# An HGRN2/short-conv encoder on eight cores: the second output quarter, the memory norm and the PSUM ring are reordered

## What was changed

In `period`, the sum of squares of the second half (`sumsq(1)`) stands before `d_f(e, 1)` or `drain(n, 1)`, `start_state` stands after the copies `e_i`, and the memory's load is issued inside period NU-1. The second quarter of an output tile goes from drain position 2 (after `outer(m, 0)`) to position 1 (before it). The memory norm's four parts are hung two quarters earlier in layer 1 and four to six quarters earlier in layer 0, with the norm's root in F10. The last output tile after the recurrence takes all 8 banks from a reset ring. In `xa_stage`, the sums of the last tile's norm stand between key projection and fold, and the engines of `xa_vw`'s copies are swapped.

```diff
--- before.py
+++ after.py
@@ -595,11 +595,11 @@
 
     TM = [(Bp[8 + c // 2][:, (c % 2) * 256:(c % 2) * 256 + 256], ("B", 8 + c // 2)) for c in range(8)]
 
-    def mem_parts(l):
+    def mem_parts(l, at):
         mn = Norm(lambda c: memf[:, c, :], "g_mem%d" % l, MEM, lambda c: ("F", c // 2),
-                  lambda c: memn[:, c, :], lambda c: ("F", 4 + c // 4), 9, TM)
-        return {(2, 3): lambda: mn.squares(range(8)), (3, 0): lambda: mn.sums(),
-                (3, 1): lambda: mn.apply(range(4)), (3, 2): lambda: mn.apply(range(4, 8))}
+                  lambda c: memn[:, c, :], lambda c: ("F", 4 + c // 4), 10, TM)
+        return {at[0]: lambda: mn.squares(range(8)), at[1]: lambda: mn.sums(),
+                at[2]: lambda: mn.apply(range(4)), at[3]: lambda: mn.apply(range(4, 8))}
 
     def copy_out(k, out, src, scale, reads, writes):
         if k % 2 == 0:
@@ -646,17 +646,17 @@
                     psb[pb][:], lhsT=vT[:, 2 * h + dd, mc * 128:(mc + 1) * 128], rhs=slot[:, 2 * h + dd, :],
                     start=(dd == 0), stop=(dd == 1)),
                     reads=[stok, ("B", 8 + h)], writes=[("ps", pb)])
-            copy_out(j, VW[:, j, p * 512:(p + 1) * 512], psb[pb][:], 1.0, [("ps", pb)], w_tok(j))
+            copy_out(j + 1, VW[:, j, p * 512:(p + 1) * 512], psb[pb][:], 1.0, [("ps", pb)], w_tok(j))
             if j % 2 == 1:
                 yield
 
     def xa_stage(take, free, g_next):
         S_BANKS, T_BANKS, O_BANKS = [0, 1, 2, 3], [4, 5], [6, 7]
-        ps_state["ring"] = list(range(8))
         scale = 1.0 / 16.0
         for p in range(2):
             xa_chan(*take(), p, kT, lambda d0: [("F", 6 + d0 // 4)], scale, 1)
             free()
+        flush(1)
         for p in range(2):
             xa_fold(*take(), p)
             free()
@@ -733,7 +733,7 @@
                 scores(k, vw)
                 if vw is not None:
                     free()
-            if 1 <= k < 6:
+            if 1 <= k < 5:
                 ps_state["ring"] = T_BANKS
                 flush(1)
             if 2 <= k < 4:
@@ -1034,13 +1034,14 @@
                 sumsq(0)
             if m is not None:
                 powers(m)
+            if m == NU - 1:
+                xa_mem(seq)
             if d is not None:
                 d_i(d, 0)
             if b is not None:
                 close(b, 0)
             if m is not None:
                 queries(m)
-                start_state(m)
             if b is not None:
                 square(1)
             if d is not None:
@@ -1048,6 +1049,8 @@
                 logs(d)
                 d_i(d, 1)
                 e_i(d, 1)
+            if m is not None:
+                start_state(m)
             if e is not None:
                 p1 = units[e][0]
                 if p1 not in wts:
@@ -1064,14 +1067,14 @@
                 finish(b, 0)
             if d is not None:
                 scan(d, 0)
+            if b is not None:
+                sumsq(1)
             if e is not None:
                 d_f(e, 1)
             else:
                 drain(n, 1)
             if n == -1:
                 flush()
-            if b is not None:
-                sumsq(1)
             if m is not None:
                 outer(m, 0)
             if b is not None:
@@ -1128,25 +1131,23 @@
         tail = {}
 
         def drain(n, pos):
-            if n < NU - 2 or pos not in (0, 2, 3, 5):
+            if n < NU - 2 or pos not in (0, 1, 3, 5):
                 return
             if not tail:
                 held = (take(), take())
                 spec = lambda tt: norm_x(g_next, tt, (8, 9, 8, 10)[tt], (TH3, TH2, TH3, TB)[tt])
-                tail["out"] = OutNorm(held, 8, spec, extra=mem_parts(l))
-            tail["out"].quarter(n - NU + 2, (0, 2, 3, 5).index(pos))
+                tail["out"] = OutNorm(held, 8, spec, extra=mem_parts(l, ((2, 1), (2, 2), (2, 3), (3, 0))))
+            tail["out"].quarter(n - NU + 2, (0, 1, 3, 5).index(pos))
 
         for n in range(-2, NU + 1):
             period(n)
             if n == NU - 2:
                 free(2)
-            if n == NU - 1:
-                xa_mem(seq)
+        ps_state["ring"], ps_state["n"] = [3, 4, 5, 6, 7, 0, 1, 2], 0
         for q in range(4):
             tail["out"].quarter(NT - 1, q)
         tail["out"].close()
         free(2)
-        ps_state["ring"] = list(range(8))
 
     steps = []
     outs = []
@@ -1288,7 +1289,7 @@
                             extra = {}
                             if conv:
                                 xa_mem(seq)
-                                extra = mem_parts(l)
+                                extra = mem_parts(l, ((1, 1), (1, 3), (2, 1), (2, 2)))
                             pair = (take(), take())
                             late = 10 if conv else 7
                             o = OutNorm(pair, nkc, lambda tt: norm_x(g, tt, (8, 9, 8, late)[tt], (TG, TB)[tt % 2]),
```

## What the kernel has to compute

```python
for i in range(DEPTH):                          # DEPTH = 2
    h = rmsnorm(x, norm_mix[i])
    y = short_conv_mixer(h, ...) if i % 2 == 0 else hgrn2_mixer(h, ...)
    x = x + y                                   # y = (mixed) @ w_out
    h = rmsnorm(x, norm_xattn[i])
    x = x + memory_cross_attn(h, rmsnorm(mem, norm_mem[i]), ...)
    h = rmsnorm(x, norm_ffn[i])
    x = x + swiglu(h, ffn_w_in[i], ffn_w_out[i])
return rmsnorm(x, final_norm)

# hgrn2, per chunk and head: o_inter + o_intra, with
o_inter = (q * exp(b)) @ state
new_state = exp(b_last) * state + (k * exp(b_last - b)).T @ v
# cross-attention: softmax(q k^T / 16) v, then @ w_o
```

## Where the time went without the edit

| | |
|---|---|
| median of 3 runs | 3819.69 us (3817.59 to 3933.59) |
| profiled execution | 3819.86 us; span of its slowest core 3818.2 us, granted clock 0.991 |
| spans of the 8 cores | 3810.4 to 3818.2 us |
| busy share of the span | PE 96%, DVE 47%, ACT 36%, POOL 14% |
| chain that ended last | PE 81%, DVE 8%, ACT 5%, issue 4% |

### Its profile

The page is one execution under the profiler, slowest core; times in us unless marked ns, Lnnn a source line. Parts: engine busy times, 40 slices in busy tenths (PEclk is TensorE's granted clock), DMA queues, the critical chain, the costliest instruction groups (busy, mean ns, idle before and its releaser), DMA issues.

```text
span 3818.2 us, 54223 instructions; the slowest of 8 cores (3810.4 to 3818.2 us)
## 1 busy us (share of the span) xinstructions
PE 3647.2 (96%) x18832; PEld 1769.8 (46%) x18832; DVE 1798.3 (47%) x2716; ACT 1386.5 (36%) x2431; POOL 524.5 (14%) x696
## 2 busy tenths in 40 slices
PE   6999999999998999999989999999999989999998
PEld 2445444444554544444434444444455545444443
DVE  4554522226777653313365644223277775523225
ACT  3235410115776462010342354110267754520104
POOL 0002100000443120000111021000014431200002
PEclk9999999999999999999999999999999999999999
DMA  5326021211121511221364340121212116011212
GB/s 123 56 45 100 1 45 34 43 35 34 23 41 30 95 26 23 38 40 34 94 193 65 65 70 12 36 42 34 45 23 44 25 34 111 1 34 34 45 34 89
DMA packets 59130, 190.32 MB, mean 50 GB/s; under 512 B 2928, under 2 KB 23536, under 8 KB 42992
## 3 DMA queue, kind: packets, MB, share of 16 engines
q0 software_dynamic: 34496, 142.62, 22.0%
q1 hardware_dynamic: 24368, 44.23, 3.6%
HBM read 312.67 MB, written 16.78 MB: 86 GB/s over the span
## 4 chain that ended last, share of the span: by engine, by line
PE 81%; DVE 8%; ACT 5%; issue 4%; POOL 1%; DMA 1%; DVEq 0%; SPq 0%; ACTq 0%; POOLq 0%
PE ps L558 32%; PE ps L479 12%; PE ps L433 7%; PE ps L504 7%; PE ps L719 5%; PE ps L674 5%; PE ps L797 5%; PE ps L364 2%; PE ps L619 2%; DVE hT_sb L383 2%; DVE F_sb L853 1%; ACT L886 1%; ACT F_sb L886 1%; ACT B_sb L356 1%; PE ps L634 1%
## 5 line engine op out<-in xcount | busy, mean ns | idle before, releaser
L558 PE MATMUL ps<-hT_sb,slot 128*128 128x512 bf16 x5632 | 1218.2, 379 | 0.0
L558 PEld LDWEIGHTS ps<-hT_sb,slot 128*128 128x128 bf16 x5632 | 551.1, 98 | 664.5
L564 ACT ACTIVATE F_sb<-ps 128x512 f32<-128x512 f32 x352 | 210.3, 597 | 1410.6 <-PE ps L558 1398.0
L566 DVE TENSOR_TENSOR aT_sb<-ps,F_sb 128x512 bf16<-128x512 f32 x352 | 243.1, 692 | 944.7 <-PE ps L558 929.7
L479 PE MATMUL ps<-aT_sb,slot 128*128 128x512 bf16 x2048 | 443.3, 379 | 0.0
L433 PE MATMUL ps<-aT_sb,slot 128*128 128x512 bf16 x1792 | 400.8, 382 | 2.7 <-DVE B_sb L841 2.7
L797 PE MATMUL ps<-hT_sb,slot 128*128 128x512 bf16 x1536 | 359.7, 379 | 36.7 <-ACT F_sb L809 22.7
L1313 POOL DMA_DIRECT2D slot<-wp x140 | 82.2, 588 | 2168.4 <-PE ps L558 1218.9
L504 PE MATMUL ps<-hT_sb,slot 128*128 128x512 bf16 x1536 | 348.0, 386 | 23.2 <-DVE hT_sb L383 11.3
L479 PEld LDWEIGHTS ps<-aT_sb,slot 128*128 128x128 bf16 x2048 | 200.4, 98 | 241.6
L483 DVE TENSOR_TENSOR xT_sb<-ps,xT_sb 128x512 f32<-128x512 f32 x256 | 177.2, 692 | 264.3 <-PE ps L479 264.3
(11 more groups left out here) (122 smaller groups left out, 3358.1 us busy)
## 6 DMA issues: line engine op xcount, KB each, us to landing
slot<-wp POOLq DMA_DIRECT2D x124, 1024.0 KB, 9.1
xT_sb<-xT SPq DMA_DIRECT2D x7, 2048.0 KB, 16.8
outT<-xT_sb SPq DMA_DIRECT2D x7, 2048.0 KB, 7.4
slot<-wp POOLq DMA_DIRECT2D x16, 768.0 KB, 9.9
F_sb<-memT SPq DMA_DIRECT2D x4, 1024.0 KB, 13.0
xT_sb<-xT SPq DMA_DIRECT2D x8, 256.0 KB, 5.6
hT_sb<-xT SPq DMA_DIRECT2D x1, 2048.0 KB, 13.1
F_sb<-xT SPq DMA_DIRECT2D x1, 2048.0 KB, 22.4
```

The costliest lines, as they stand in the source:

```text
L558: P.pe(lambda e, kc=kc, pb=pb, co=co, ts=ts: e.matmul(psb[pb][:], lhsT=slot[:, kc, co:co + 128], rhs=hT[:, kc, ts], start=(kc == 0), stop= ...
L564: P.act(lambda e, pa=pa, fs=fs: e.activation(out=Fp[fs], in_=psb[pa][:], func=AF.Silu), reads=[("ps", pa)], writes=[("F", fs)])
L566: P.dve(lambda e, pbk=pbk, fs=fs, lc=lc, ts=ts: e.tensor_tensor(out=aT[:, lc, ts], in0=psb[pbk][:], in1=Fp[fs], op=ALU.mult), reads=[("ps" ...
```

## Expected

TensorE, busy 96% of the span, bounds the kernel; idle-time gains of 3.8, 4.5 and 3.4 us make 11.7 us per sequence, 23 us for two, the full periods' 0 to 5 us being offset: 3798 us, between 3784 and 3812 us.

## Measured

The change takes the kernel from 3819.26 us to 3791.81 us (medians of 4 runs each). The profiled execution's slowest core spans 3790.9 us, against 3818.2 us before.

What follows compares the result with a forecast made beforehand.

Steps and rivals of the forecast that it cites:

- full periods: The 14 full periods of a sequence: almost nothing won, 0 to 5 us in all.
- last periods of the recurrence and entrance of layer 1's cross-attention: Mixer's last periods win 3.8 us; waits of key projection and fold behind the mixer win 4.5 us, per sequence.
- layer 0's entrance: Layer 0's waits of 2.4 and 1.0 us at key projection and fold both go: 3.4 us per sequence.
- as much off for waits that only move: Deduction equal to the full periods' 0 to 5 us, for waits such as the second half's finish or ScalarE's fold copies.
- the frame: Whole kernel: TensorE bounds it, no matmul is added or removed, so only its small idle time can be won.
- a quarter of the output projection (16 matmuls), put in front of the recurrence's outer products: Last periods: about 3.5 us of matmuls run in the outer products' 4.1 us wait for ScalarE's copy; 3.8 us won.
- the wait of 1.9 us for the finished first read-out: Mixer's last periods: this wait stays or grows a little, since VectorE's queue sets it.
- layer 1's entrance: Behind the mixer: key projection's 3.5 us and fold's 1.0 us waits go, by other banks, earlier memory norm and norm's sums.
- the same work stays between them: Full periods, VectorE from powers to finish: unchanged work, so TensorE only arrives sooner and waits longer; almost nothing won.
- squares ahead of ScalarE's copies: ScalarE's queue: root and memory's squares delay copies, 4 us in each of four stages; with drain gains lost, about 3830 us.

Runs made afterwards that it cites:

- The period edits: Kernel before with two edits alone: second half's sum of squares before the forget-gate projection, start of the state after the value copies; 3812.4 us, ratio 0.9982.

## Review

### Why the prediction was right, and where it was wrong

The time, 3791.1 us, lies inside the forecast of 3784 to 3812 us around 3798 us, and the kernel is faster, as forecast. That the sum came so near is in part luck: one term was 14 us too large, and the others together were 18 us too small.

**The main cause.** TensorE sets the time, and the change removes idle time of TensorE; the largest piece is at the entrance of layer 0's cross-attention, 11.6 of 27.3 us in the traces. There the memory norm's last four operations (2.24 us on VectorE) no longer stand just ahead of the projection of the memory to keys, and the sums of squares of the last tile's norm fill the wait ahead of the fold of the keys into the query weights. The stretch from the output projection to the third score block went from 94.27 and 92.50 us to 87.75 and 87.37 us. With the cross-attention edits alone on the kernel before (layer 0's earlier memory norm, the sums ahead of the fold, the swapped copies), the time was 3804.2 us, 14.6 us less; with the memory norm's earlier places alone, 3810.3 us, 8.3 us less. The next piece is the recurrence's full periods: 7.7 us in the traces, and 7.5 us there with the one moved sum of squares alone (8.5 us in the time).

| term | forecast, both sequences | traces |
|---|---|---|
| last periods of the recurrence and entrance of layer 1's cross-attention | -16.6 us | -2.5 us |
| layer 0's entrance | -6.8 us | -11.6 us |
| layer 0 behind it | none | -4.4 us |
| full periods | 0 to -5 us, and as much off for waits that only move | -7.7 us |

**Right: the frame and layer 0.** TensorE's busy time stayed (3647.2 and 3647.1 us), and in the sum only idle time was won. In layer 0 both waits forecast to go, 2.4 and 1.0 us, went. The term was still too small: it left out the waits of the memory norm's sums (0.87 us in sequence 0) and the clock. Behind the 2.40 us wait the granted clock was 0.50 of full speed, which is 1.2 GHz, and the key projection took 8.81 instead of 7.15 us. Also left out was the stretch behind, where the wait in the value product fell from 2.65 to 1.62 us (0.66 + 0.96 us).

**Wrong: a quarter of the output projection (16 matmuls), put in front of the recurrence's outer products, wins 3.8 us per sequence.** The step that failed was to take a covered wait as a won wait. The outer products' waits of 1.69 and 2.42 us came back as waits of 1.55 and 2.41 us of the second attention block, a few instructions later. That block reuses the PSUM bank of the sum of squares, the bank is free when ScalarE has taken the root of that sum, and the root now stands behind the moved quarter's own squares in ScalarE's queue. With the quarter put back and all else as changed, the kernel took 3785.7 us, 5.5 us less. The quarter loses these 5.5 us only together with the memory's squares that hang on it (below): with the quarter in front and the memory norm one quarter later the kernel took 3784.0 us. So by itself the quarter in front won next to nothing, as far as these two kernels show, where 7.6 us were forecast. The forecast also had the wait of 1.9 us for the finished first read-out stay or grow; it fell to 0.9 us in sequence 0 and 1.3 us in sequence 1, and with the quarter put back it was 1.9 us again.

**Right by itself, wrong in company: layer 1's entrance wins 4.5 us per sequence.** The key projection's wait of 3.5 us and the fold's of 1.0 us did go, and with the quarter put back the stretch with the last periods and this entrance fell by 4.5 and 5.1 us (from 116.82 and 116.89 to 112.31 and 111.84 us). That the size fits is partly luck: the key projection there also went from 8.81 to 7.15 us, which the forecast left out, and a new wait of 1.2 us ahead of the scores took most of that back. The step that failed was to add this gain to that of the moved quarter, as if the two were independent. The moved quarter carries the memory's squares, and in the last period that puts 3.35 us of them ahead of the same root; the quarter after it then waited 3.78 us, and its 48 matmuls took 12.31 instead of 10.52 us, the first 3.5 us of them at a granted clock of 0.50. With the memory norm one quarter later in layer 1 alone, the kernel took 3784.0 us, 7.1 us less than as changed. The forecast named squares ahead of ScalarE's copies as the way to be slower; the mechanism was there, in the roots rather than the copies, and its price was paid in layer 1 only.

**Wrong: the full periods win almost nothing.** It was right that VectorE runs without a gap from the powers of the decay to the finish of the read-out, and that its work counts in the period. The step that failed was to take "the same work stays between them" for the same time. Moving the sum of squares earlier let GpSimd's product (L1006) run earlier against VectorE's decay of the state (L908). Beside that product the decay took mostly 1.1 us before, 1.4 us at most, and 0.82 us after, also with the sum of squares moved alone. Most periods went from 18.8 or 18.9 us to 18.55 us, which is as much as the decay lost, and with the sum of squares moved alone VectorE's busy time between the first and the last value projection fell from 215.64 to 211.48 us.

**What stays open.** The period edits (6.4 us), the cross-attention edits (14.6 us) and the quarter (5.5 us the other way) leave 12.1 us, by difference only, for the reset ring of PSUM banks, layer 1's earlier memory norm and the earlier load of the memory. Most of it lies at layer 1's entrance: 9.6 us in the two stretches with the quarter put back. Which of the edits wins it is not shown. With the memory norm alone, layer 1's stretch took 117.51 and 115.16 us, and with the cross-attention edits alone its wait of 3.5 us stayed; the ring alone was not tried, nor were the swapped copies, so the shorter wait in the value product has no shown cause either.

### What to carry to other kernels

An engine's wait that work is moved into is won only if that work adds nothing to the queues that feed the next instructions: ask what else the moved work issues on the other engines, and who waits behind it there. Before moving a block, list everything that hangs on it, here a norm's squares, since they move too. Two moves that cost nothing apart can cost together when they meet in one queue. Where an engine other than the bottleneck is full and sets the pace, look at the length of its operations, not only at their number: here one operation of 0.42 us took 0.82 to 1.42 us beside another engine's.

### What the runs showed of the hardware that was not expected

- VectorE's decay of 128x256 elements took 0.42 us alone, and 0.82 to 1.42 us beside GpSimd's product of 128x512. In the two periods compared it ended 0.28 and 0.29 us behind that product, whenever it had started. An operation of 128x256 elements with one input in PSUM took 0.40 us beside the same product.
- TensorE's clock after a wait is not settled by the wait alone. Behind a wait of 2.41 us the 16 matmuls of the next quarter took 3.62 us in the changed kernel and 4.94 us with the memory norm one quarter later; behind 2.40 us in layer 0 the granted clock was 0.50, behind 2.30 us in the next sequence 1.00. With the sum of squares moved alone, layer 0's wait was again 2.40 us and the key projection took 7.15 instead of 8.81 us. A difference of 1 to 2 us between two kernels can be the clock alone.
